# Scan cell's stabiliser: two 4-row parts in one zeroed 128-row tile, broadcast by one pair of products a head

### What does this kernel compute?

```python
bcum = jnp.cumsum(jax.nn.log_sigmoid(to_chunks(f_pre)), axis=-1)
g = bcum + lax.cummax(ic - bcum, axis=3)
...
m_t = jnp.maximum(bcum + m_prev[..., None], g)
...
log_d = bcum[..., :, None] - bcum[..., None, :] + ic[..., None, :] - m_t[..., :, None]
d_intra = jnp.exp(jnp.where(causal, log_d, -jnp.inf))
sc = jnp.einsum('bhctd,bhcsd->bhcts', qc, kc) * d_intra
num = num + jnp.einsum('bhcts,bhcse->bhcte', sc, vc)
den = den + jnp.sum(sc, axis=-1)
```

### Which lines change?

The high part (rows 0 to 3) and the low part (rows 32 to 35) of the stabiliser stand in one tile `stab` of 128 rows, whose other rows GpSimd has set to zero; it does so once in each layer, behind the transposes of the normalised input that held the space before. The selector becomes a column of 128 rows with ones at row h and row 32 + h (`pair_r`, made once on VectorE by adding two slices of the identity). So a head takes two products of 128 rows in place of four products of 4 rows, and the mask's product as before. VectorE waits for the zeroing before it writes the high part. The column of epsilon moves into a free column of the tile of statistics.

```diff
-        gr_hl = arr[0:H, 22, 0:2 * S].rearrange("p (r s) -> p r s", s=S)
+        stab = arr[:, 22, 0:S]
+        pair_r = sb("pair_parts", [P, 8], F32R)
...
-        epsc = sb("eps_column", [P, 1])
+        epsc = st[:, 10, 0:1]
...
-            nc.gpsimd.memset(epsc[:, :], EPS).then_inc(pool_done, GC("eps"))
+            nc.gpsimd.memset(epsc, EPS).then_inc(pool_done, GC("eps"))
...
                     layer_rows(1)
+                pool.wait_ge(pe_done, PC.at(("hT", 3)))
+                nc.gpsimd.memset(stab.bitcast(F32), 0.0).then_inc(pool_done, GC("stab0"))
                 pool.wait_ge(act_done, SC.at("mlz"))
...
-                link(nc.vector.tensor_copy(gr_hl[:, 0, :], gr[:, 0, :]))
+                dve.wait_ge(pool_done, GC.at("stab0"))
+                link(nc.vector.tensor_copy(stab[0:H, :], gr[:, 0, :]))
                 if l == 0:
                     dve.wait_ge(const_in, 16)
                     link(nc.vector.tensor_copy(ident_r[:, :], ident))
                     link(nc.vector.tensor_copy(mask_r, con(C_MLN)))
-                link(tt(gr_hl[:, 1, :], gr[:, 0, :], gr_hl[:, 0, :].bitcast(F32), ALU.subtract), "mlstab")
+                    link(tt(pair_r[:, 0:H], ident[:, 0:H], ident[:, 32:32 + H], ALU.add))
+                link(tt(stab[32:32 + H, :], gr[:, 0, :], stab[0:H, :].bitcast(F32), ALU.subtract), "mlstab")
...
                     b = begin("mld", h)
-                    sel = ident_r[0:H, h:h + 1].to_broadcast([H, P])
-                    for n in range(2):
-                        mm(b[:, 0:S], sel, gr_hl[:, n, :], start=n == 0, stop=False, skip_group_check=True)
-                        mm(b[:, S:TRI], sel, gr_hl[:, n, P:S], start=False, stop=False, skip_group_check=True)
+                    sel = pair_r[:, h:h + 1].to_broadcast([P, P])
+                    mm(b[:, 0:S], sel, stab, start=True, stop=False, skip_group_check=True)
+                    mm(b[:, S:TRI], sel, stab[:, P:S], start=False, stop=False, skip_group_check=True)
```

### What did one profiled run look like?

How to read it: one execution, slowest core, us unless ns; L and a number is a source line. 1 busy time by engine, 2 the same in 40 slices (tenths; PEclk the granted TensorE clock), 3 DMA queues, 4 the chain that set the end, 5 groups by cost and what they waited for, 6 DMA issues and landing times.

```text
span 1790.9 us, 26684 instructions
## 1 busy us (share of the span) xinstructions
PE 1759.2 (98%) x10522; PEld 1575.4 (88%) x10522; DVE 1185.4 (66%) x1566; ACT 1019.9 (57%) x1402; POOL 121.2 (7%) x202
## 2 busy tenths in 40 slices
PE   7999999999999999999999999999999999999998
PEld 7988888888999888888889978899999988889997
DVE  5865766666757486766668676676666986466654
ACT  6955557454676655644555856654446426565443
POOL 5000000000000000000000000500003550000000
PEclk9999999999999999999999999999999999999999
DMA  9546655566665566555666564466565515356663
GB/s 296 167 140 178 181 166 164 166 191 190 207 179 163 147 183 174 156 182 171 191 191 192 180 187 131 142 186 188 183 185 180 162 42 176 114 164 185 184 186 105
DMA packets 166189, 306.77 MB, mean 171 GB/s; under 512 B 12362, under 2 KB 24564, under 8 KB 165936
## 3 DMA queue, kind: packets, MB, share of 16 engines
q1 hardware_dynamic: 163168, 298.91, 55.8%
q0 software_dynamic: 2896, 6.15, 1.0%
HBM read 303.97 MB, written 1.05 MB: 170 GB/s over the span
## 4 chain that ended last, share of the span: by engine, by line
PE 93%; DVE 3%; ACT 2%; DMA 1%; issue 1%; SPq 0%; DVEq 0%; ACTq 0%
PE bank L1621 50%; PE bank L1639 31%; PE bank L2008 3%; PE bank L2038 2%; PE bank L1651 1%; PE bank L1926 1%; DVE h_lo L1069 1%; PE bank L1669 1%; DVE weights_lo L1028 1%; PE bank L1661 0%; DMA weights_raw<-in_w_out_dram 0%; DMA weights_raw<-in_w_in_dram 0%; ACT weights_hi L563 0%; PE bank L1854 0%; PE bank L1819 0%
## 5 line engine op out<-in xcount | busy, mean ns | idle before, releaser
L1028 DVE TENSOR_TENSOR weights_lo<-weights_raw,weights_hi 128x1024 fp32r<-128x1024 f32 x560 | 670.0, 1228 | 404.2 <-ACT weights_hi L563 401.4
L563 ACT ACTIVATE weights_hi<-weights_raw 128x1024 fp32r<-128x1024 f32 x560 | 575.5, 1056 | 426.2 <-DMA weights_raw<-in_w_in_dram 177.8
L1639 PE MATMUL bank<-h_hi,weights_hi 128*128 128x256 f32 x1376 | 391.5, 285 | 4.0 <-DVE h_lo L1069 2.5
L1639 PE MATMUL bank<-h_hi,weights_lo 128*128 128x256 f32 x1376 | 390.2, 284 | 0.0
L1639 PE MATMUL bank<-h_lo,weights_hi 128*128 128x256 f32 x1376 | 390.1, 284 | 0.0
L1621 PE MATMUL bank<-weights_hi,h_hi 128*128 128x512 f32 x928 | 364.1, 392 | 2.4 <-DVE h_lo L1082 1.6
L1621 PE MATMUL bank<-weights_hi,h_lo 128*128 128x512 f32 x928 | 361.3, 389 | 0.0
L1621 PE MATMUL bank<-weights_lo,h_hi 128*128 128x512 f32 x928 | 361.1, 389 | 0.0
L1621 PE MATMUL bank<-weights_hi,arena_parts 128*128 128x512 f32 x928 | 292.7, 391 | 3.4 <-DVE weights_lo L1028 1.8
L1639 PEld LDWEIGHTS bank<-h_hi,weights_hi 128*128 128x128 f32 x1376 | 264.9, 193 | 5.6 <-issue 2.1
L1639 PEld LDWEIGHTS bank<-h_hi,weights_lo 128*128 128x128 f32 x1376 | 264.9, 193 | 0.5
(11 more groups left out here) (314 smaller groups left out, 1673.5 us busy)
## 6 DMA issues: line engine op xcount, KB each, us to landing
weights_raw<-in_w_in_dram SPq DMA_DIRECT2D x224, 512.0 KB, 3.7
weights_raw<-in_f_w_up_dram SPq DMA_DIRECT2D x96, 512.0 KB, 3.9
weights_raw<-in_f_w_down_dram SPq DMA_DIRECT2D x48, 512.0 KB, 3.7
weights_raw<-in_w_up_dram SPq DMA_DIRECT2D x40, 512.0 KB, 3.7
weights_raw<-in_c_w_pw_dram SPq DMA_DIRECT2D x24, 512.0 KB, 3.7
weights_raw<-in_ab_w_in_dram SPq DMA_DIRECT2D x20, 512.0 KB, 4.2
weights_raw<-in_w_mem_kv_dram SPq DMA_DIRECT2D x16, 512.0 KB, 3.7
weights_raw<-in_w_out_dram SPq DMA_DIRECT2D x16, 512.0 KB, 3.7
```

The costliest lines, as they stand in the source:

```text
L563: nc.scalar.activation(w_hi[:, q % SPLIT, 0:w], raw[:, n % RAW, 0:w], ACT.Copy).then_inc(hi_done, 1)
L1028: tt(w_lo[:, n % RAW, 0:w], raw[:, n % RAW, 0:w], w_hi[:, q % SPLIT, 0:w].bitcast(F32), ALU.subtract)\
L1639: ins = mm(bs[i][:, j, :], wp[:, kk, f * P:(f + 1) * P], sp_[:, 2 * u + kk, :], start=first and u == us[0] and kk == 0 and n == 0 and j == ...
```

### What were the times without the change?

| what | value |
|---|---|
| median of 3 executions | 1795.24 us |
| the three executions | 1795.24, 1795.34, 1791.68 us |
| span of the profiled execution (the only time told of it) | 1790.9 us |
| TensorE busy (PE) | 1759.2 us, 98% |
| VectorE busy (DVE) | 1185.4 us, 66% |
| ScalarE busy (ACT) | 1019.9 us, 57% |
| GpSimd busy (POOL) | 121.2 us, 7% |
| chain that ended last | PE 93%, DVE 3%, ACT 2% |

### Faster or slower?

New time over old: 0.995, so faster.

The changed kernel takes 1786.79 us (median of 5 executions, 1784.40 to 1787.12) against 1793.29 us for the kernel before, measured beside it (median of 5). The ratio is 0.995 with a 95% interval from 0.9937 to 0.9963: faster by half a per cent, with 0.37% as the least that the interval allows; the two medians alone lie 6.5 us apart, 0.36%. The forecast was 0.3% (1789.9 of 1795.24 us). Its direction was right and its size too small.

A forecast was written before the change was run, and what follows sets the result against it. TensorE was taken to set the end (98% busy, 93% of the chain of waits). Savings of 2.5 us from fewer products and 2.9 us from the clock, 5.4 us together, gave 1789.9 us, between 1786.2 and 1793.2.

The forecast's parts named there:

- TensorE's work passes to the end: Scan cell, both layers: what TensorE loses or saves there should reach the kernel's end nearly whole, as buffers are full.
- The products: Scan cell: one pair of small products fewer per head, 0.31 us each, four heads in two layers, 2.5 us saved.
- The clock: Behind the 4-row products: 128-row products keep the clock up, so the mix regains 1.4 + 1.5 = 2.9 us.
- The way to the other side: Second layer: GpSimd zeroes late, holds VectorE and delays the low parts the projections need, about 1799 us; slower given 0.05.

### Why was the prediction right in direction and too small?

**The main cause.** The kernel became faster because TensorE, which sets the end (98% busy, 93% of the chain of waits), no longer alternates between products of 4 rows and products of 128 rows in the scan cell, and has half as many of them, and because its clock no longer falls to 1.2 GHz behind them. In the traces the products take 4.24 us less over both layers and the mix behind them 3.02 us less, 7.3 us or 0.4% together; the measured ratio is 0.995 (0.9937 to 0.9963), so this lies inside its interval.

**TensorE's work passes to the end: right, with an exception.** The forecast held that what TensorE saves in the scan cell reaches the end nearly whole. TensorE was 7.7 us ahead behind the second layer, but only 5.0 us at its last product in that execution. The clock fell twice further on, each time behind a wait of TensorE that the kernel before has too:

The changed kernel at the first of them (in brackets the idle time and what ended it):

```profile
1032.70 0.47 PE L1626 MATMUL bank<-weights_hi,arena_parts 128*128 128x512 f32 x1 [1.81 <-DVE weights_lo L1031]
...
1034.13 1.05 PE L1626 MATMUL bank<-weights_hi,arena_parts 128*128 128x512 f32 x2
1034.98 0.63 PE L1626 MATMUL bank<-weights_lo,arena_parts 128*128 128x512 f32 x1
```

The kernel before at the same place:

```profile
1041.00 0.47 PE L1621 MATMUL bank<-weights_hi,arena_parts 128*128 128x512 f32 x1 [1.79 <-DVE weights_lo L1028]
...
1042.22 0.61 PE L1621 MATMUL bank<-weights_hi,arena_parts 128*128 128x512 f32 x2
1042.67 0.39 PE L1621 MATMUL bank<-weights_lo,arena_parts 128*128 128x512 f32 x1
```

The wait is the same, 1.8 us; behind it two products take 0.85 us in one and 0.45 us in the other. Each of the two falls cost about 1.5 us of the lead. They vary from execution to execution: the changed kernel profiled again had one of them, and its five timed executions lie at 1786.8 to 1787.1 us with a mean clock of 0.997 (three) and at 1784.4 to 1784.8 us with 0.999 (two). They do not go with the height of the products: a kernel with all 4-row products in front of the masks had both falls behind the same two waits, and one with four products a head of 128 rows had neither, though its wait is as long, 1.81 us. So it is not shown that the change brought them.

**The products: the term that was mis-sized.** The forecast gave 2.5 us, 0.31 us for a pair that goes in each of eight heads, and left the rest of a head at 0.6 us. Measured, this term is 4.24 us (some 0.2 us of it the clock's), because a head in the middle of a layer's four fell from 0.91 to 0.34 us. The step that failed was to price a product by the distance to the next start and to take that as its own cost: the forecast had no term for the changes between 4 and 128 rows, and so left at their old price the products that stay. The 0.31 us from the pair to the mask's product, and the 0.31 us of the mask's product itself, held what TensorE loses when the next product has another number of rows. The runs took the two apart. With only the order changed, all 4-row products first and the masks behind, the same 20 products of a layer took 2.51 us in place of 3.51: six changes fewer, 0.17 us each. With the four products a head kept, but each of 128 rows, the stretch took 2.40 us, and halving their number from there brought it to 1.49 us. So of layer 1's 2.0 us, 1.1 us belong to the changes of height, which the forecast put at nothing, and 0.9 us to the number of products, 0.23 us a pair and not 0.31.

The loads of the stationary operand (PEld) show where it is lost. The kernel before in layer 1, from the first 4-row product to the mix, with a mask's product (L1752) between products of 4 rows:

```profile
586.67 0.36 PE L1749 MATMUL bank<-arena_parts,ident_parts 4*128 4x256 f32 x1
...
587.24 0.19 PEld L1752 LDWEIGHTS bank<-constants_parts,ident_parts 128*128 128x128 f32 x1
587.24 0.38 PE L1752 MATMUL bank<-constants_parts,ident_parts 128*128 128x256 f32 x1
587.55 0.18 PEld L1749 LDWEIGHTS bank<-arena_parts,ident_parts 4*128 4x128 f32 x1
587.56 0.38 PE L1749 MATMUL bank<-arena_parts,ident_parts 4*128 4x256 f32 x1
...
590.18 1.17 PE L1679 MATMUL bank<-arena 128*128 128x128 f32 x8
```

The changed kernel, where all have 128 rows:

```profile
583.23 0.22 PE L1754 MATMUL bank<-arena_parts,pair_parts 128*128 128x128 f32 x1
583.24 0.19 PEld L1756 LDWEIGHTS bank<-constants_parts,ident_parts 128*128 128x128 f32 x1
583.29 0.33 PE L1756 MATMUL bank<-constants_parts,ident_parts 128*128 128x256 f32 x1
583.34 0.19 PEld L1753 LDWEIGHTS bank<-arena_parts,pair_parts 128*128 128x128 f32 x1
583.46 0.28 PE L1753 MATMUL bank<-arena_parts,pair_parts 128*128 128x256 f32 x1
```

Among equals the load of the next operand begins 0.05 to 0.12 us ahead of its product, while the one before still runs (583.34 against 583.46). At a change of height it begins with its product (587.24 and 587.24, 587.55 and 587.56): it is not brought forward. The Trainium skill, TensorEngine Tiling (Array Packing), section Key Properties, says that changing the tiling mode drains TensorE. The 0.17 us measured for a change between 4 and 128 rows would fit such a drain; that products of 4 and of 128 rows stand in different modes is not shown by any run here.

**The clock: right.** The forecast took the few working rows for the cause of the fall and 2.9 us for its price; in the traces the mix behind the products takes 3.02 us less. With four pairs a head of 128 rows in place of one, the products took 4.21 us, longer than the 3.51 us of before, and the clock stayed at 1.00 in both layers: the length of the stretch does not bring the fall, and rows of zeros did not either. A rival to the few rows are the changes of height themselves, at each of which TensorE loses 0.17 us. With all 4-row products in front of the masks there are no more changes than in the changed kernel (to the 4-row transposes ahead and back to 128 rows), and the clock still fell in one layer of two; that speaks against the rival, but it is a single fall and does not rule it out.

The fall is likely and not certain: it came in 6 of 8 layers with 4 rows, or with the new pair read over 36 rows, and in none of 8 with 128. In both profiles of the kernel before this term is 3 us. The mean clock of the timed executions fits it: 0.997 in the median of the changed kernel's five, 0.995 in that of 25 executions of the kernel before that were timed later, where two falls of 3.4 us at half speed would make 0.002 (an estimate from the 0.66 over 5 us). How often it falls over all executions was not measured.

**The way to the other side: did not come.** The forecast feared that GpSimd would come late to the zeroing in the second layer and hold VectorE, for about 1799 us. In the trace the zeroing there, 0.3 us from 479.2 us on, stands some 35 us ahead of VectorE's write into the tile at 515.05 us, and VectorE's share of the chain is 3% before and after.

### What carries over to other kernels?

Short products of few rows among products of 128 rows cost TensorE twice here: 0.17 us at each change of height, and in most layers the clock behind them. Where zeroed rows are to be had off the critical path, use all 128 rows, and where not, put the small products together. When an operation is priced by the distance to the next start, ask whether its neighbour changes something that the distance holds, and price the operations that stay with their new neighbours too.

### What did the runs show of the hardware that was not expected?

- TensorE, busy in the profile without a gap, was set to half its clock behind products of 4 rows: 0.66 over 5 us in both layers of two profiles. With these products in front of the masks it fell in one layer of two. Products of 36 rows lost it in one layer of two.
- 36 rows are no better than 4 for the change of height: a head takes 0.68 us against 0.34 us with 128 rows, and the mask's product 0.32 us against 0.17 us.
- The same idle gap of 1.8 us was followed by a fall of the clock in the changed kernel (0.61 over the 4 us behind it) and in the kernel with the 4-row products first (0.61), and not in the kernel before.
